# Value products of one-map attention heads in pairs, on two column halves of the matmul array

**Profiler page.** The page is one execution under the profiler, slowest core; times in us unless marked ns, Lnnn a source line. Parts: engine busy times, 40 slices in busy tenths (PEclk is TensorE's granted clock), DMA queues, the critical chain, the costliest instruction groups (busy, mean ns, idle before and its releaser), DMA issues. The chain is left out here.

```text
span 3702.5 us, 50830 instructions
## 1 busy us (share of the span) xinstructions
PE 3420.1 (92%) x19457; PEld 2918.3 (79%) x19457; DVE 2022.2 (55%) x3434; ACT 1870.0 (51%) x2956; POOL 369.3 (10%) x788
## 2 busy tenths in 40 slices
PE   8997998677998899999999699999998999999998
PEld 6886777245798788877888588888887888799997
DVE  4334565674666577777666555555554333543334
ACT  2223674573566587767784355655553333332332
POOL 0000222250110100011000101000001000100000
PEclk9998999686999999999999899999999999999999
DMA  5547443867331323343331711111123222421221
GB/s 165 161 141 234 154 132 118 303 197 189 87 73 63 138 96 133 125 139 112 106 107 68 252 49 49 44 46 40 25 82 124 91 91 91 152 75 69 91 69 52
DMA packets 237700, 419.54 MB, mean 113 GB/s; under 512 B 33856, under 2 KB 134976, under 8 KB 228640
## 3 DMA queue, kind: packets, MB, share of 16 engines
q1 hardware_dynamic: 196992, 338.39, 28.5%
q0 software_dynamic: 15712, 66.83, 5.5%
q10 hardware_dynamic: 24768, 11.24, 1.2%
HBM read 334.83 MB, written 80.12 MB: 112 GB/s over the span
## 5 line engine op out<-in xcount | busy, mean ns | idle before, releaser
L1528 PE MATMUL rPV<-rV,rPTr 128*128 128x64 f32 (+1 forms) x2592 | 336.6, 271 | 1.7 <-ACT rPTr L1596 1.7
L1528 PEld LDWEIGHTS rPV<-rV,rPTr 128*128 128x128 f32 x2592 | 326.4, 191 | 10.7 <-DVE rO L1685 1.5
L1596 ACT ACTIVATE rPTr<-rTP 128x512 f32<-128x512 f32 (+1 forms) x360 | 189.4, 554 | 267.0 <-PE rTP L1517 264.6
L2807 ACT ACTIVATE gRU<-rLG 128x512 f32<-128x512 f32 (+1 forms) x64 | 41.7, 652 | 498.0 <-PE rLG L2624 498.0
L2624 PE MATMUL rLG<-gA_hi,gW_hi 128*128 128x320 f32 (+2 forms) x784 | 222.9, 334 | 7.9 <-DVE gW_lo L2846 6.1
L2624 PE MATMUL rLG<-gA_hi,gW_lo 128*128 128x320 f32 (+2 forms) x784 | 222.6, 334 | 0.0
L1580 ACT ACTIVATE rX<-rX,rmx 128x1168 f32<-128x1168 f32 (+7 forms) x128 | 210.0, 1641 | 24.8 <-DVE rmx L1648 24.8
L2624 PE MATMUL rLG<-gA_lo,gW_hi 128*128 128x320 f32 (+2 forms) x784 | 222.4, 333 | 0.0
L2624 PE MATMUL pLG<-fA_hi,fW_hi 128*128 128x512 f32 (+1 forms) x544 | 208.3, 383 | 14.5 <-DVE fW_lo L2846 11.0
L1121 ACT ACTIVATE fajunk<-faS,fav 128x2064 int8<-128x2064 f32 (+4 forms) x120 | 205.6, 1713 | 12.1 <-DMA y<-fY 9.8
L2624 PE MATMUL pLG<-fA_hi,fW_lo 128*128 128x512 f32 (+1 forms) x544 | 207.6, 382 | 0.0
(11 more groups left out here) (455 smaller groups left out, 8801.1 us busy)
## 6 DMA issues: line engine op xcount, KB each, us to landing
fW_raw<-w_up SPq DMA_DIRECT2D x32, 1024.0 KB, 5.0
fW_raw<-w_down SPq DMA_DIRECT2D x32, 1024.0 KB, 5.0
gW_raw<-w_up SPq DMA_DIRECT2D x32, 1024.0 KB, 5.0
gW_raw<-w_down SPq DMA_DIRECT2D x32, 1024.0 KB, 4.9
qT<-qOUT SPq DMA_DIRECT2D x40, 512.0 KB, 3.4
sKB<-cache_kb SPq DMA_DIRECT2D x8, 2048.0 KB, 12.9
sVB<-cache_vb SPq DMA_DIRECT2D x8, 2048.0 KB, 12.6
kT<-ktz ACTq DMA_DIRECT2D x17, 640.0 KB, 4.0
```

Source lines behind the costliest of these rows:

```text
L1528: mm = pe.matmul(pv[:, 0:size], PTr[n % 3][:, j - 4 * k, :], V[:, j, a:a + size], start=(j == 0), stop=(j == blk[t] - 1))
L1596: act.activation(PTr[n % 3][:, 0:size, :], TP[bank_use[("p", n)] % 2][:, 0:size, :], ACT.Copy).then_inc(s_pt, 1)
L2807: act.activation(RU[:, 0:nt * P].rearrange("p (n w) -> p n w", n=n), UP[f % 2][:, 0:n, 0:width], ACT.Relu).then_inc(s_ru, 1)
```

**Old kernel.**

- time, median of three: 3702.78 us
- profiled execution: time, span: 3704.57 us, 3702.5 us
- mean granted TensorE clock (1 is full): 0.96
- PE (matmul) busy: 3420.1 us, 92%
- PEld (weight load) busy: 2918.3 us, 79%
- DVE busy: 2022.2 us, 55%
- ACT busy: 1870.0 us, 51%
- POOL busy: 369.3 us, 10%

**Computes.**

```python
# group A (H_A = 8, DH = 64, one shared value head)
logits = einsum('bqhd,bqkd->bqhk', qa, k_sel) * DH_A ** -0.5 - slope_a * dist
p = softmax(where(valid, logits, -inf))
o_a = einsum('bqhk,bqkd->bqhd', p, v_sel)
# group B (H_B = 4, two maps per head, DV_B = 128)
p = softmax(where(adm, logits_of_two_maps, -inf))
o_b = einsum('bhql,bqhe', p[:, :, 0] - lam * p[:, :, 1], vb)
```

**Patch.**

- For the one-map heads, two heads g and g + 1 are taken together (`apply_pair`). The value block (128 keys x 64 columns) is now the weight, and the transposed map (128 x 128) moves; head g writes partitions 0 to 63 of the PSUM bank, head g + 1 partitions 64 to 127, by `tile_position`.
- The product is thus transposed (value columns x queries). VectorE copies it to SBUF (`sum_up`, 128 x 128, both heads), TensorE transposes it back into the same bank (`fold`), and the two `output` operations read from there.
- PTr has four buffers in place of three. ScalarE copies the groups of both heads in turn, with the softmax of the next two jobs behind groups 0 and 1 (`take_pair`). Logits are issued by `logits_until`, three or four jobs ahead.
- In the attention of the samples, the sync queue stores the first selection masks (sections 0 and 1) in place of GpSimd's, between the loads of values 1 and keys 2, and each store has its own semaphore. The scratch row of ScalarE's selection in the first MLP moves to memory that attention used, so its first step waits for the last store of attention.

```diff
-    XB, AHEAD, WARM = 4, 4, 4
+    XB, FIRST, WARM, RING = 4, 4, 4, 4
...
+            def fold(g):
+                f = folds_before(g)
+                pe.wait_ge(s_sum, f + 1)
+                pe.transpose(PV[g // 2 % 2][:, P:2 * P], ES[:, :], idn[:, :]).then_inc(s_fold, 1)
+
+            def apply_pair(g):
...
+                def products(k):
+                    if m == 0:
+                        pe.wait_ge(s_v[k], 16)
+                    if k == 0 and g >= 4:
+                        pe.wait_ge(s_out, outputs_before(g - 2))
+                    pe.wait_ge(s_pt, place(g + 1, k) + 1)
+                    last = min(4 * k + 4, blk[t]) - 1
+                    for j in range(4 * k, last + 1):
+                        for r in range(2):
+                            mm = pe.matmul(pv[r * DH:(r + 1) * DH, 0:P], V[:, j, 0:DH],
+                                           PTr[place(g + r, k) % RING][:, j - 4 * k, :],
+                                           start=(j == 0), stop=(j == blk[t] - 1), tile_position=(0, r * DH))
...
+                for h in (g, g + 1):
+                    transposes(h, 0)
+                logits_until(g + 4)
+                if groups[t] == 1 and m > 0:
+                    fold(g - 2)
+                for k in range(1, groups[t]):
+                    for h in (g, g + 1):
+                        transposes(h, k)
+                    if k == 1 and m > 0:
+                        fold(g - 2)
+                    products(k - 1)
+                logits_until(g + 5)
+                products(groups[t] - 1)
...
+            def take_pair(g):
+                t = g // JOBS
+                for k in range(max(groups[t], 3)):
+                    if k in (1, 2) and g + 1 + k < NG:
+                        softmax(g + 1 + k)
+                    if k < groups[t]:
+                        copy(g, k)
+                        copy(g + 1, k)
...
+            def sum_up(g):
+                f = folds_before(g)
+                dve.wait_ge(s_pvg, turned(g + 1))
+                if g % JOBS == 0 and g > 0:
+                    dve.wait_ge(s_fq, 4 * (g // JOBS))
+                if f > 0:
+                    dve.wait_ge(s_fold, f)
+                dve.tensor_copy(ES[:, :], PV[g // 2 % 2][:, 0:P]).then_inc(s_sum, 1)
...
+                if m % 2 == 0 and 0 < m <= H_A:
+                    sum_up(g - 2)
                 if m % 2 == 0 and first:
                     invert_sums(g)
                     combine(g)
+                if m % 2 == 1 and 0 < m - 1 <= H_A:
+                    output(g - 3)
+                    output(g - 2)
                 if g + 3 < NG:
                     take(g + 3)
...
+            stream_values(0)
+            stream_values(1)
+            for j, (kind, i) in enumerate(closing):
+                if closed_in[j] < 2:
+                    hand_over(sp, on[kind], i, HD[j % 2], s_close, s_store[j], j, scores, masks)
+            stream_keys(2)
...
+                if i == 0 and h == 0:
+                    act.wait_ge(att.stored, 16 * HALF)
                 act_bisect(act, on["act"], i, h, powers, bd)
```

More of the change, by code:

```diff
@@ L1144, in dve_bisect, with dve_close @@
                     powers[:, :], chain.widths[r][:, :], n, bounds[:, t:t + 1])
-def dve_close(dve, chain, i, part, D, s_close, s_store, closed, by_sign, ring=1):
+def dve_close(dve, chain, i, part, D, s_close, s_store, closed, by_sign):
     n, r = chain.keys(i), i % len(chain.S)
@@ L1154, in dve_close @@
             dve.wait_ge(s_close, closed * CLOSE)
-        if closed >= ring:
-            dve.wait_ge(s_store, 16 * (closed // ring))
+        if closed > 0 and s_store is not None:
+            dve.wait_ge(s_store, 16 * closed)
     for k in CLOSE_PARTS[part]:
@@ L1279, in attend_prompt @@
         DT = sb("DT", [P, PKEYS - FAR])
-        PTr = [sb(f"PTr{i}", [P, 4, P]) for i in range(3)]
+        PTr = [sb(f"PTr{i}", [P, 4, P]) for i in range(RING)]
+        OM = ES = sb("ES", [P, P])
         O = [sb(f"O{i}", [P, D_MODEL]) for i in range(2)]
-        OM = sb("OM", [P, DV_B])
         OT = sb("OT", [P, DC, P])
@@ L1322, in attend_prompt @@
         s_out = sem("s_out")
+        s_sum = sem("s_sum")
+        s_fold = sem("s_fold")
         s_fq = sem("s_fq")
@@ L1338, in outputs_before, with place, turned, folds_before @@
             return sum(1 for i in range(g) if applied(i))
+        def place(g, k):
+            if g % JOBS < H_A:
+                return groups_before(g - g % 2) + 2 * k + g % 2
+            return groups_before(g) + k
+        def turned(g):
+            return place(g, groups[g // JOBS] - 1) + 1
+        def folds_before(g):
+            return sum(1 for i in range(0, g, 2) if i % JOBS < H_A)
         def combined_before(g):
@@ L1357, in bank_users @@
                         bank("f", k, (s_fc, k + 1))
-                if applied(g):
+                if m < H_A:
+                    for k in range(groups[t] if m % 2 == 0 else 0):
+                        for h in (g, g + 1):
+                            bank("p", place(h, k), (s_pt, place(h, k) + 1))
+                elif applied(g):
                     for k in range(groups[t]):
-                        bank("p", groups_before(g) + k, (s_pt, groups_before(g) + k + 1))
+                        bank("p", place(g, k), (s_pt, place(g, k) + 1))
             for k in range(2 * TN - 2, 2 * TN):
@@ L1466, in run_tensor @@
         def run_tensor(pe):
-            used = {"banks": 0}
+            used = {"banks": 0, "logits": 0}
             def free_bank():
@@ L1474, in free_bank, with logits_until, logits @@
                 return TP[u % 2]
-            def logits(g, some=slice(None)):
+            def logits_until(count):
+                for g in range(used["logits"], min(count, NG)):
+                    logits(g)
+                used["logits"] = max(used["logits"], min(count, NG))
+            def logits(g):
                 t, m = divmod(g, JOBS)
@@ L1488, in logits @@
                 q, km = (QA[t % QR][:, m], 0) if m < H_A else (QB[t % QR][:, m - H_A], 1 + m - H_A)
-                for k in range(halves[t])[some]:
+                for k in range(halves[t]):
                     h = halves_before(g) + k
@@ L1498, in logits, with transposes @@
                     mm.then_inc(s_qk, 1)
+            def fold(g):
[3 more added lines that the diff above has]
+            def apply_pair(g):
+                t, m = divmod(g, JOBS)
+                pv = PV[g // 2 % 2]
+                def transposes(h, k):
+                    if k == 0:
+                        pe.wait_ge(s_ex, h + 1)
+                    bank = free_bank()
+                    for j in range(4 * k, min(4 * k + 4, blk[t])):
+                        tr = pe.transpose(bank[:, j - 4 * k, :], X[h % XB][:, j * P:(j + 1) * P], idn[:, :])
+                    tr.then_inc(s_tr, 1)
+                def products(k):
[10 more added lines that the diff above has]
+                                           start=(j == 0), stop=(j == blk[t] - 1), tile_position=(0, r * DH))
+                            if j == last:
+                                mm.then_inc(s_pvg, 1)
+                for h in (g, g + 1):
[4 more added lines that the diff above has]
+                for k in range(1, groups[t]):
+                    for h in (g, g + 1):
+                        transposes(h, k)
[4 more added lines that the diff above has]
+                products(groups[t] - 1)
@@ L1500, in apply @@
             def apply(g):
                 t, m = divmod(g, JOBS)
[L1505 to L1512, removed]
+                pe.wait_ge(s_cb, combined_before(g))
+                a = DH + (m - H_A) // 2 * DV_B
@@ L1520, in products @@
                 def products(k):
[L1521 to L1525, removed]
+                    n = place(g, k)
+                    if k == 0:
+                        pe.wait_ge(s_out, outputs_before(g - 3))
                     pe.wait_ge(s_pt, n + 1)
                     for j in range(4 * k, min(4 * k + 4, blk[t])):
-                        mm = pe.matmul(pv[:, 0:size], PTr[n % 3][:, j - 4 * k, :], V[:, j, a:a + size],
+                        mm = pe.matmul(pv[:, 0:DV_B], PTr[n % RING][:, j - 4 * k, :], V[:, j, a:a + DV_B],
                                        start=(j == 0), stop=(j == blk[t] - 1))
                     mm.then_inc(s_pvg, 1)
-                early = g + AHEAD < NG and groups[t] > 1
                 transposes(0)
+                if m == H_A + 1:
+                    fold(g - 3)
                 for k in range(1, groups[t]):
                     transposes(k)
-                    if k == 1 and early:
-                        logits(g + AHEAD, slice(0, 1))
                     products(k - 1)
-                if g + AHEAD < NG:
-                    logits(g + AHEAD, slice(1, None) if early else slice(None))
+                logits_until(g + 5)
                 products(groups[t] - 1)
@@ L1556, in run_tensor @@
```

(76 more changed lines are left out.)

**Predicted.** The prediction took TensorE to bound both attention parts. From 3703 us it took 107 for products and added 10 for folds, 18 for mode changes and 20 for waits: 3644 us, between 3605 and 3690.

**After the run.** The kernel needs nearly the same time, 0.41% more.

The changed kernel took 3714.12 us (median of six runs, 3709.05 to 3721.92) against 3698.63 us for the kernel before (six runs beside them, 3693.33 to 3703.33). The ratio is 1.0041, with a 95% interval of 1.0029 to 1.0052. The prediction said 3644 us.

What follows compares the result with a forecast made beforehand.

Steps and rivals of the forecast that it cites:

- 107 us off the products: One-map heads' value products in both attention parts: 253 us falls to 146 us, so 107 us less.
- two half-array records side by side as 0.12 us: One-map value products: a couple of half-array records takes 0.12 us, 1216 of them 146 us.
- 18 us for changing between whole array and halves: TensorE's mode change, twice in each of 176 groups, estimated at 0.05 us each: 18 us added.
- 10 us for folding the product back: 64 TensorE transposes that fold the one-map product back, 0.15 us each: 10 us added.
- 20 us for waits on ScalarE: TensorE sometimes waits for ScalarE's copy behind a softmax, 0.3 us for each of 64 pairs: 20 us added.
- The old products were reckoned at 253 us: One-map value products before the change: 2432 records at 0.104 us each, 253 us in all.
- The rival, that the halves take turns: One-map products: 2432 records stay at 0.11 us or more, nothing saved, 3755 us; chance of slower 0.07.
- VectorE's copies off the path: VectorE's 64 copies of the pairs' products are off the path, within some 3 us either way.
- A cost of a few us, as the prediction allowed: Mask stores in the attention of the samples: off the path, within some 3 us either way.

**Why the prediction was wrong.**

**The cause.** The change made the kernel 15.5 us slower, because what it took from the one-map heads it more than gave back in the two-map heads, which compute the same as before. Two runs part the sum. With everything in the change but the column halves (new order of jobs, folds, ScalarE's order, mask stores; the products on the whole array) the kernel took 3782.55 us against 3699.97 us before: that costs 83 us. The column halves on top of it bring it to 3714.12 us: they give 68 us. In the profiled execution of the changed kernel the stretches of the two-map heads are 68 us longer, and those of the one-map heads 62 us shorter, after the logits that only moved between them are taken out; the attention of the samples ends within 0.3 us of where it did, and the time behind the last product of attention is 937.3 for 938.0 us.

**Where the two-map heads lost.** Two places in the order of the engines were found by runs; they are not all of it.
- In the two-map heads the logits of a job ahead no longer stand between transposes and products. A pair with five key blocks then takes 5.45 in place of 3.54 us, as TensorE waits 0.67 us for ScalarE's copy, VectorE 2.39 us for the logits that it has to take next, and TensorE 1.34 us for VectorE's combination of the two maps. With the first half of those logits back in its place the kernel took 3694.89 us, 19 us less. In the kernel before, the same place taken away cost 33 us (3733.31 us).
- At the step from one-map to two-map heads VectorE's order puts the copy of the last pair in front of the combination, and the pair's two outputs in front of a later take of logits, and TensorE's logits are one job less far ahead. TensorE stood 2.82 us there in one stretch. With that first half given back, and the logits in the last pair issued one job earlier, but the copy still in front, the kernel took 3706.39 us; with copy and outputs moved behind the takes as well, in eight of the 16 tiles, 3672.0 us, 0.9916 of the kernel before.

So with both mended 29 us of gain come through. The two-map stretches of this last kernel are still 30 us longer than before (451.6 for 421.6 us). About half of that is in the first part, where TensorE waits 17.4 us for VectorE's combinations in place of 5.5; seven of its eight tiles did not get the mended order of VectorE. No run shows what removes it, and none puts back ScalarE's order or the mask stores alone.

**The one-map heads: the net came out, its terms did not.** For the one-map heads the prediction took 107 us off the products, with two half-array records side by side as 0.12 us, and put against them 18 us for changing between whole array and halves, 10 us for folding the product back, 20 us for waits on ScalarE: 59 us net. The trace has them 62 us shorter. That the halves work side by side was right, and a little better than said: couples of records start 0.109 us apart, 133 us for all 1216. The change of mode was priced at 0.05 us by no row, and takes about 0.15 us: 53 us for 352 of them, three times the 18 us. The old products were reckoned at 253 us (2432 records, 0.104 us each), so by these prices products and changes gain 253 - 133 - 53 = 67 us (an estimate; the run with the whole array says 68 us), not the 89 us of the prediction. What folds and waits cost net is then about 5 us, not 30, so that 62 us stand beside 59 us is in part luck. The waits are there: in the second part TensorE stood 10.2 us in front of transposes for ScalarE's copies between 2100 and 2750 us, in 26 places, where before there was no such wait. The rival, that the halves take turns, fell: two whole-array records took 0.21 us, and a couple of halves takes 0.109 us.

**The step that failed.** The prediction summed the terms of the heads whose code it read as changed, and called VectorE's copies off the path. No term of the sum stood for the two-map heads, and no row of one was read. But they lost the half of the logits that stood before their products; these are the lines of the full diff:

```diff
-                early = g + AHEAD < NG and groups[t] > 1
                 transposes(0)
...
                 for k in range(1, groups[t]):
                     transposes(k)
-                    if k == 1 and early:
-                        logits(g + AHEAD, slice(0, 1))
                     products(k - 1)
-                if g + AHEAD < NG:
-                    logits(g + AHEAD, slice(1, None) if early else slice(None))
+                logits_until(g + 5)
                 products(groups[t] - 1)
```

The trace of the kernel before had the price. A two-map pair with five key blocks keeps VectorE and TensorE in a loop of 3.54 us, with hardly 0.2 us of idle time of TensorE, and the 0.83 us of logits in that place cover the 0.77 us of two copies; take them out, and the copies, the take and the combination follow each other. At the step from one kind of head to the other TensorE already waited in the kernel before:

```profile
2431.88 0.60 PE L1528 MATMUL rPV<-rV,rPTr 128*128 128x64 f32 x4
...
2433.29 1.97 PE L1496 MATMUL rLG<-rK,rQB 128*128 128x512 f32 x8 [0.82 <-DVE rmx L1648]
...
2435.09 1.05 PE L1517 MATMUL rTP<-ridn,rX 128*128 128x128 f32 x8
```

VectorE's combination (1.97 us) and take (1.22 us) ended 0.82 us too late for these logits, so anything put ahead of them in VectorE's order lengthens the wait. Moving the copy and the outputs behind the takes was worth 34 us once the logits came early enough (3706.39 to 3672.0 us), and 8.5 us without that (3694.89 to 3686.38 us): the copies were on the path at the step.

**The mask stores: no sign of a cost, but no run alone.** In the two profiled executions the attention of the samples ends at the same time (last products at 851.2 for 851.5 us). In the other kernels with the new stores it ended at 851.7 to 859.0 us, but about half of that spread arose before that attention: from the last product of the query projections to its end it took 213.5 to 218.0 us with the new stores, and 212.7 and 213.9 us in the two kernels with the old. A cost of a few us, as the prediction allowed, is neither shown nor excluded.

**What to carry to other kernels.**

A change that reorders jobs has to be priced in the stretches it doesn't mean to speed up as well: ask of each instruction that moves what its old place covered, here a PSUM copy, and what waits for it next. In an engine that works through its instructions in order, one new operation can delay every later one, so look at the step between two kinds of work, and not only at the steady state of each. And two faults of order can hide each other: issuing the logits of the last pair one job earlier made the kernel slower by 11.5 us, and with VectorE's order mended it was worth 14 us. A term without a row, as the 0.05 us for a change of mode here, needs a range of its own: it was three times as large.

**What the hardware showed.**

Two column halves of the matmul array work at the same time in float32: records with weights of 64 columns and 128 columns moving started in couples 0.109 us from couple to couple (16 weight loads in 0.85 us), where one whole-array record with 64 columns moving took 0.104 us. The Trainium skill says of this, in "TensorEngine Tiling (Array Packing)", section Tiling Modes, Key Properties, that different tiles can load weights and multiply in parallel, and that a change of tiling mode drains the engine. The trace agrees with the first. For the second it shows the price: at a change in either direction TensorE's weight loads have 0.17 us of idle time (behind a group on halves at 2401.77 and 2406.40 us, in front of one at 2405.38 and 2407.42 us), and the matmuls lose about 0.15 us, 0.3 us for each group that goes over to halves and back. What I had not expected is how well the price of the products carried over from another stage: eight sets of four records on quarters of the array took 1.08 us there at the full clock (granted 1.00 between 771.3 and 772.5 us), pipeline tail included, and eight couples on halves took 1.09 us here.
